# Decode attention: score biases summed in PSUM, one matmul for the page offsets, and every page load issued by SyncE

### Which function is being tuned?

```python
k_past = cache_k[l][page_table].reshape(b_s, past, N_HEADS, HEAD_DIM)
v_past = cache_v[l][page_table].reshape(b_s, past, N_HEADS, HEAD_DIM)
f_past = cache_logf[l][page_table].reshape(b_s, past, N_HEADS)
...
F = jnp.cumsum(jnp.concatenate([f_past, logf], axis=1), axis=1)
# fox_block: s = q.k * scale + (F at the query - F at the key), masked, softmax, times v
attn = fox_block(q, k_all, v_all, F[:, past:], F, kpos[past:], kpos)
```

### Which lines change?

All 512 page loads are issued by SyncE, in order of steps, without a loop: the table's index is now a constant in the program, the register read of the page's number stays. GpSimd issues none. The loops of the other engines are unrolled too. The bias of a step is summed by two matmuls into the score's own PSUM bank ahead of the score matmuls; the offset of all later pages is one matmul for a half (`sum_after`) and is added when the scores are evacuated. The row's maximum is taken in parts, one for each step. The second half's biases are prepared during the first half's value steps. The ring keeps four steps.

```diff
-        def load_pages(eng, sequences, loaded):
-            eng.wait_ge(table_loaded, 32)
-            for half in range(2):
-                for kind, cache in enumerate((io["cache_k"], io["cache_v"])):
-                    rows = cache[0].rearrange("n t h d -> t n (h d)")
-                    with eng.Fori(0, ITERS) as j:
-                        for k in range(RING):
-                            eng.wait_ge(page_free[k], j + ((half * 2 + kind) * ITERS + 1))
-                            for b in sequences:
-                                for g in range(PG):
-                                    at = j * (RING * PG) + ((half * HB + b) * NPAGE + k * PG + g)
-                                    page = eng.value_load(table[0:1, bass.ds(at, 1)], min_val=0, max_val=cache.shape[1] - 1)
-                                    eng.dma_start(pages[:, k, b, g], rows[:, bass.ds(page, 1)].rearrange("t n c -> t (n c)")).then_inc(loaded[k], 16)
+        def load_step(eng, n):
+            half, kind, st = n // (2 * STEPS), n // STEPS % 2, n % STEPS
+            cache = (io["cache_k"], io["cache_v"])[kind]
+            rows = cache[0].rearrange("n t h d -> t n (h d)")
+            if n >= RING:
+                eng.wait_ge(page_free[n % RING], n // RING)
+            for b in range(HB):
+                for g in range(PG):
+                    at = (half * HB + b) * NPAGE + st * PG + g
+                    page = eng.value_load(table[0:1, at:at + 1], min_val=0, max_val=cache.shape[1] - 1)
+                    eng.dma_start(pages[:, n % RING, b, g], rows[:, bass.ds(page, 1)].rearrange("t n c -> t (n c)")).then_inc(page_loaded[n % RING], 16)
...
-            load_pages(sp, range(0, HB // 2), page_loaded_sp)
+            sp.wait_ge(table_loaded, 32)
+            for n in range(4 * STEPS):
+                load_step(sp, n)
...
-            load_pages(pool, range(HB // 2, HB), page_loaded_pool)
...
+                    for i in range(PG):
+                        page = st * PG + i
+                        last = nc.vector.tensor_scalar(s[:, page * PAGE:(page + 1) * PAGE], sc[:, g % 2, i * PAGE:(i + 1) * PAGE], after[:, page:page + 1], None, ALU.add)
+                        last.then_inc(sc_evac, 1)
+                    dve.wait_ge(sc_evac, (g + 1) * PG)
+                    nc.vector.tensor_reduce(max_parts[:, st:st + 1], cols, AX_X, ALU.max).then_inc(max_chain, 1)
...
-                nc.vector.tensor_reduce(shift[:], s[:], AX_X, ALU.max).then_inc(dve_chain, 1)
...
+                nc.vector.tensor_reduce(shift[:], max_parts[:], AX_X, ALU.max, negate=True).then_inc(shift_ready, 1)
...
+            def sum_after(half):
...
+                nc.tensor.matmul(after_ps, lf_spread[:], later_page[:], start=True, stop=True).then_inc(after_done, 1)
...
+            def score(half, st):
+                g = half * STEPS + st
+                if g >= 2:
+                    pe.wait_ge(sc_evac, (g - 1) * PG)
+                for i in range(PG):
+                    nc.tensor.matmul(sc[:, g % 2, i * PAGE:(i + 1) * PAGE], lf_rows[:, st * PG + i], later[:], start=(i == 0), stop=False)
```

More of the change, by code:

```diff
@@ L1659, in phase_decode @@
     STEPS = NPAGE // PG
-    ITERS = STEPS // RING
     PAST = NPAGE * PAGE
-    LOADED = HB // 2 * PG * 16
+    LOADED = HB * PG * 16
     R = HB * H * DS
+    SETUP_ZERO = 3
+    SETUP_TURNED = 6
+    LF_TURN_AFTER = 3
+    LF_SUM_AFTER = 7
     with ExitStack() as ctx:
@@ L1669, in phase_decode @@
         lf_rows = m.sb("lf_rows", [P, NPAGE, R])
+        lf_total = m.sb("lf_total", [P, H])
+        lf_spread = m.sb("lf_spread", [P, R])
+        in_block = m.sb("in_block", [P, HB])
+        later_parts = m.sb("later_parts", [P, HB, NPAGE])
+        later_page = m.sb("later_page", [P, NPAGE])
         after = m.sb("after", [P, NPAGE])
@@ L1677, in phase_decode @@
         new_t = m.sb("new_t", [NS, R])
+        max_parts = m.sb("max_parts", [P, STEPS + 1])
         shift = m.sb("shift", [P, 1])
@@ L1701, in phase_decode @@
         misc = m.ps("misc", [P, 512])
-        tot_ps, new_ps, pn_ps = misc[:, 0:NPAGE], misc[:, 32:64], misc[0:NS, 64:192]
+        after_ps, new_ps, pn_ps = misc[:, 0:NPAGE], misc[:, 32:64], misc[0:NS, 64:192]
         hm_ps, sel_ps = misc[:, 192:200], misc[:, 200:264]
@@ L1707, in phase_decode @@
         table_loaded = m.sem("table_loaded")
-        page_loaded_sp = [m.sem(f"page_loaded_sp{k}") for k in range(RING)]
-        page_loaded_pool = [m.sem(f"page_loaded_pool{k}") for k in range(RING)]
+        page_loaded = [m.sem(f"page_loaded{k}") for k in range(RING)]
         page_free = [m.sem(f"page_free{k}") for k in range(RING)]
@@ L1712, in phase_decode @@
         masks = m.sem("masks")
-        consts = m.sem("consts")
+        later_built = m.sem("later_built")
+        new_masks_built = m.sem("new_masks_built")
         setup = m.sem("setup")
@@ L1717, in phase_decode @@
         lf_ready = m.sem("lf_ready")
-        tot_done = m.sem("tot_done")
+        lf_chain = m.sem("lf_chain")
+        spread_ready = m.sem("spread_ready")
+        after_done = m.sem("after_done")
         after_ready = m.sem("after_ready")
-        bias_done = m.sem("bias_done")
-        bias_evac = m.sem("bias_evac")
         new_done = m.sem("new_done")
+        new_evac = m.sem("new_evac")
         kt_done = m.sem("kt_done")
@@ L1727, in phase_decode @@
         sc_evac = m.sem("sc_evac")
+        max_chain = m.sem("max_chain")
         shift_ready = m.sem("shift_ready")
@@ L1734, in phase_decode @@
         pt_copied = m.sem("pt_copied")
+        inv_chain = m.sem("inv_chain")
         o_picked = m.sem("o_picked")
-        dve_chain = m.sem("dve_chain")
         out_done = m.sem("out_done")
@@ L1772, in _ @@
         def _(pool):
[L1773 to L1778, removed]
             pool.wait_ge(table_loaded, 32)
@@ L1784, in _ @@
             chain.link(nc.gpsimd.memset(later[:], 1.0))
-            chain.link(nc.gpsimd.affine_select(out=later[:], in_=later[:], compare_op=ALU.is_ge, fill=0.0, base=-1, pattern=[[-1, PAGE]], channel_multiplier=1))
+            nc.gpsimd.affine_select(out=later[:], in_=later[:], compare_op=ALU.is_ge, fill=0.0, base=-1, pattern=[[-1, PAGE]], channel_multiplier=1).then_inc(later_built, 1)
             ms, us = mask_s[:].rearrange("p (b t) -> p b t", b=DB), upto_s[:].rearrange("p (b t) -> p b t", b=DB)
@@ L1791, in _ @@
             chain.link(nc.gpsimd.affine_select(out=us, in_=us, compare_op=ALU.is_ge, fill=0.0, base=0, pattern=[[DS, DB], [1, DS]], channel_multiplier=-1))
-            nc.gpsimd.affine_select(out=us, in_=us, compare_op=ALU.is_ge, fill=0.0, base=0, pattern=[[-DS, DB], [0, DS]], channel_multiplier=1).then_inc(consts, 1)
-            load_pages(pool, range(HB // 2, HB), page_loaded_pool)
+            nc.gpsimd.affine_select(out=us, in_=us, compare_op=ALU.is_ge, fill=0.0, base=0, pattern=[[-DS, DB], [0, DS]], channel_multiplier=1).then_inc(new_masks_built, 1)
         @block.scalar
@@ L1797, in _ @@
             for half in range(2):
[L1798 to L1804, removed]
+                for st in range(STEPS):
+                    g = half * STEPS + st
+                    if g >= 2:
+                        act.wait_ge(sc_done, g - 1)
+                    for b in range(HB):
+                        act.wait_ge(kt_done, g * 8 + 2 * b + 1)
+                        nc.scalar.activation(k_t[:, g % 2, b, 0:2].rearrange("p c t -> p (c t)"), kt[:, 2 * b % 4], ACT.Copy).then_inc(kt_evac_act, 1)
                 act.wait_ge(shift_ready, half + 1)
                 nc.scalar.activation(probs_new[:], s[:, PAST:], ACT.Exp, bias=shift[:], accum_out=sums[:, STEPS:STEPS + 1]).then_inc(exp_new, 1)
[L1807 to L1811, removed]
+                for st in range(STEPS):
+                    g = half * STEPS + st
+                    if g >= RING:
+                        act.wait_ge(pt_done, g - RING + 1)
+                    nc.scalar.activation(probs[:, g % RING], s[:, st * STEP:(st + 1) * STEP], ACT.Exp, bias=shift[:],
+                                         accum_out=sums[:, st:st + 1]).then_inc(exp_done, 1)
         @block.vector
@@ L1817, in _ @@
             start.link(nc.vector.memset(q_blocks[:], 0.0))
-            start.link(nc.vector.memset(after[:, 0:1], 0.0))
             for half in range(2):
                 tokens = ident[0:NS, half * HB * DS:(half + 1) * HB * DS].rearrange("p (b q) -> p b q", b=HB)
[L1821 to L1824, removed]
+                last = nc.vector.tensor_copy(sel[:, half].rearrange("p (b h q) -> p b h q", b=HB, h=H),
+                                             tokens.unsqueeze(2).to_broadcast([NS, HB, H, DS]))
@@ new lines, in _, with lf_copy @@
+            start.link(last)
+            start.link(nc.vector.tensor_copy(head_sel[:].rearrange("p (b h q) -> p b h q", b=HB, h=H),
+                                             ident[0:H, 0:H].unsqueeze(1).unsqueeze(3).to_broadcast([H, HB, H, DS])))
+            assert start.n == SETUP_ZERO
```

(270 more changed lines are left out.)

6 lines of the change are left out of this document (added).

### Where does the old version spend its time?

The page is one execution under the profiler, slowest core; times in us unless marked ns, Lnnn a source line. Parts: engine busy times, 40 slices in busy tenths (PEclk is TensorE's granted clock), DMA queues, the critical chain, the costliest instruction groups (busy, mean ns, idle before and its releaser), DMA issues. The chain is left out here.

```text
span 3808.1 us, 52765 instructions
## 1 busy us (share of the span) xinstructions
PE 3488.4 (92%) x18932; PEld 2413.4 (63%) x18932; DVE 1710.7 (45%) x2708; ACT 1174.9 (31%) x1611; POOL 1196.8 (31%) x1146
## 2 busy tenths in 40 slices
PE   7999999796966999999999999999799999978998
PEld 5777777672814555656565656565367777757887
DVE  3222221251516556555655555555244353445554
ACT  4221221040314445454545454554410000000110
POOL 0000000133333566666666666666500000000000
PEclk9999999796977999999999999999899999989999
DMA  4222332399884121212121212100212111136765
GB/s 147 96 93 102 119 110 78 137 353 353 295 323 99 25 45 34 45 34 45 34 45 34 46 34 45 34 17 12 85 54 77 44 44 55 55 101 186 207 212 163
DMA packets 215996, 392.36 MB, mean 103 GB/s; under 512 B 60135, under 2 KB 102120, under 8 KB 213775
## 3 DMA queue, kind: packets, MB, share of 16 engines
q1 hardware_dynamic: 195079, 322.22, 27.2%
q0 software_dynamic: 20768, 68.17, 4.8%
HBM read 288.50 MB, written 101.99 MB: 103 GB/s over the span
## 5 line engine op out<-in xcount | busy, mean ns | idle before, releaser
L928 DVE TENSOR_REDUCE at_max_parts<-at_mx 128x1 f32<-128x512 f32 (+3 forms) x1152 | 731.4, 646 | 498.3 <-PE at_mx L997 428.9
L802 POOL TENSOR_TENSOR at_pair_sum<-at_probs 128x1024 f32<-128x1024 f32 x224 | 532.0, 2375 | 428.5 <-ACT at_probs L852 428.5
L852 ACT ACTIVATE at_probs<-at_st,at_gap 128x1024 f32<-128x1024 f32 x448 | 497.5, 1112 | 526.9 <-PE at_st L1029 525.9
L1049 PE MATMUL at_o_ps<-at_probs,at_v 128*64 128x512 f32 (+3 forms) x2304 | 544.9, 584 | 0.0
L1028 PE MATMUL at_st<-at_q_all,at_k_all 128*128 128x512 f32 (+3 forms) x1152 | 477.4, 414 | 0.0
L997 PE MATMUL at_mx<-at_k_one,at_q_top 67*128 67x512 f32 (+3 forms) x1152 | 454.0, 395 | 8.7 <-DVE at_max_parts L928 5.9
L1029 PE MATMUL at_st<-at_q_one,at_k_one 67*128 67x512 f32 (+3 forms) x1152 | 439.6, 382 | 0.0
L1028 PEld LDWEIGHTS at_st<-at_q_all,at_k_all 128*128 128x128 f32 x1152 | 218.5, 190 | 225.9 <-ACT at_probs L852 108.7
L93 PE MATMUL ga_acc<-ga_h_high,ga_w_high 128*128 128x512 f32 x768 | 312.3, 407 | 22.5 <-DVE ga_h_low L1293 21.0
L94 PE MATMUL ga_acc<-ga_h_low,ga_w_high 128*128 128x512 f32 x768 | 308.7, 402 | 0.0
L95 PE MATMUL ga_acc<-ga_h_high,ga_w_low 128*128 128x512 f32 x768 | 308.4, 402 | 0.0
(11 more groups left out here) (302 smaller groups left out, 4974.5 us busy)
## 6 DMA issues: line engine op xcount, KB each, us to landing
dc_pages<-in_cache_k_dram SPq DMA_DIRECT2D x128, 256.0 KB, 6.0
dc_pages<-in_cache_k_dram POOLq DMA_DIRECT2D x128, 256.0 KB, 5.7
dc_pages<-in_cache_v_dram SPq DMA_DIRECT2D x128, 256.0 KB, 7.1
dc_pages<-in_cache_v_dram POOLq DMA_DIRECT2D x128, 256.0 KB, 5.7
pj_x<-in_x_prompt_dram SPq DMA_DIRECT2D x32, 512.0 KB, 3.7
scratch_h_t<-pj_h_t SPq DMA_DIRECT2D x8, 2048.0 KB, 9.9
at_q_raw<-scratch_q_t SPq DMA_DIRECT2D x128, 128.0 KB, 3.0
at_k_raw<-scratch_k_t SPq DMA_DIRECT2D x64, 256.0 KB, 4.1
```

The lines of the kernel that those rows point to most:

```text
L802: chain.link(nc.gpsimd.tensor_tensor(pair, first, second, ALU.add))
L852: nc.scalar.activation(probs[:, s % RING], st[:, s % 2], ACT.Exp, bias=bias).then_inc(exp_done, 1)
L928: nc.vector.tensor_reduce(max_parts[:, b % AHEAD, t, c:c + 1], mx[:, bank_of["unit", k] % 2, 0:width], AX_X, ALU.max).then_inc(bank_done, 1)
L1049: last = nc.tensor.matmul(o_ps[half * HD:(half + 1) * HD, b % 2, at:TILE], v[:, h % 2, 4 * c + own], probs[:, s % RING, half, at:TILE], st ...
```

### What were the times without the change?

| what | value |
| --- | --- |
| time, median of 3 runs | 3808.41 us (3807.77 to 3811.89) |
| the profiled execution's own time | 3809.71 us |
| its span | 3808.1 us |
| TensorE busy | 3488.4 us (92%) |
| VectorE busy | 1710.7 us (45%) |
| page loads issued by SyncE / by GpSimd | 256 / 256, 256 KB each |
| median from issue to landing: keys by SyncE, by GpSimd | 6.0 us, 5.7 us |
| the same for values | 7.1 us, 5.7 us |

### What did the forecast say?

SyncE's issuing was to bound decode: first load at 720, 511 periods of 1.13 us, some 12 us to the end, store near 1310 instead of 1145.22. That is 164 us more: 3973 us, 8 times in 10 between 3935 and 4010.

### What happened to the run time?

The edit cost 4.2% of the run time.

The changed kernel takes 3968.14 us (median, 3965.7 to 3970.79); the kernel before, on the same chip, 3808.9 us. The ratio is 1.0419, 95% interval [1.0403, 1.0436]: slower by 159 us.

A forecast was written before the change was run, and what follows sets the result against it.

The forecast's parts named there:

- Before, the page transfers bound the key and the value steps: Decode's key and value steps before the change: DMA at 387 GB/s, a 256 KB page in 0.68 us, eight in 5.4 us.
- One issuer could not keep up: SyncE's issuing in decode: 1.23 us a load before; with all 512 loads, 9 us a step against 5.4 us of transfer.
- A constant index takes 0.08 to 0.1 us off a load and leaves about 1.13 us: SyncE's work per page load: the shorter register operation and its gap go, leaving an estimated 1.13 us a load.
- First load at 720, last at 1297, some 12 us to the end, store near 1310: Decode's timeline: 511 periods of 1.13 us are 577 us; result's store near 1310 instead of 1145.22, 164 us more.
- What the change removes or adds elsewhere lies off the path: Decode outside issuing: removed bias passes, long maximum and load stops, and added bias matmuls and evacuations, do not count.
- TensorE at a lower clock may add a few us: TensorE in decode: idling between steps, it runs at a lower clock, which may add a few us.
- The rival: Decode's loads: issuing under 0.68 us leaves transfers the bound, 347 us at 387 GB/s, about 3758 us; chance of faster 0.06.

### Why was the prediction right?

The prediction was 3973 us, between 3935 and 4010; measured were 3968.14 us. The main cause of the loss is the issuing of 512 page loads by one engine: a load cost SyncE 1.124 us of its own instructions, while its 256 KB take 0.65 us at the 405 GB/s that the same queue reached without the table reads, so decode took as long as its issues. A step's eight loads took 9.0 us to issue, where TensorE needs 5.95 us for a key step once pages come in time. Three runs show it, beside the kernel before at 3807.04 us: with the loads shared by SyncE and GpSimd again and the rest of the change kept, the kernel took 3754.02 us; with all loads on SyncE but constant page numbers in place of the table read and its register instructions, 3756.43 us; with the loads alone moved to SyncE in the old kernel, 4018.4 us (timed once).

- *Before, the page transfers bound the key and the value steps.* Right for the value steps, where TensorE waited for pages; wrong for the key steps, and harmless by luck. The kernel before, two key steps of TensorE four steps apart, its waits for pages, and the longest of SyncE's waits for slots:

```profile
996.05 1.93 PE L1969 MATMUL dc_sc<-dc_k_t,dc_q_blocks 128*32 128x256 f32 x32
...
1017.79 1.93 PE L1969 MATMUL dc_sc<-dc_k_t,dc_q_blocks 128*32 128x256 f32 x32
...
PE dc_o L2001 <- DMA dc_pages<-in_cache_v_dram: 45.2, 19, 4.0
...
SPq L1753 <- DVEq L1869: 68.5, 15, 30.0
```

The score matmuls of a step start at 996.05 us and those of the fourth step behind it at 1017.79, 5.4 us a step, with TensorE busy 20.00 of 20.00 us from 1000 to 1020 us; among its waits there is none for a key page. So TensorE set the pace there, and its 5.4 us a step happened to be the 5.4 us in which the transfers move eight pages at 387 GB/s. Eight issues of 1.124 us, 9.0 us, are beyond either, so the forecast did not suffer.

- *One issuer could not keep up.* Right. In the changed kernel the rate was 231 to 237 GB/s in key and value steps, SyncE never waited for a free slot, and TensorE waited 202.6 us for pages. That one issuer's instructions set this, and not its queue, was only argued from durations in the prediction; the run with constant page numbers shows it, with 405 GB/s on the same queue. The Trainium skill (DMA: Bandwidth & Descriptors, Issuing engines are not separate DMA queues) says that issuing from several engines saves only the sequencer's time, which is usually small beside the DMA. The first half agrees: 405 GB/s from one engine, 411 from two in the like stretch. The second does not hold here: 1.124 us of issuing against the 0.65 us in which the queue moves a page.
- *A constant index takes 0.08 to 0.1 us off a load and leaves about 1.13 us.* Right: 1.124 us, against 1.205 us with the loop's index when SyncE issued all loads of the old kernel (waits for slots left out), 0.08 us less. The estimate came from one register operation and one gap read in the old trace.
- *First load at 720, last at 1297, some 12 us to the end, store near 1310.* Measured 719.53, 1293.85, 10.65 us and 1304.50. Of the 5.5 us between, 3 us come from the period, 1.4 from the end, and the rest from the start and from rounding up to 1310.
- *What the change removes or adds elsewhere lies off the path.* Right for this kernel, as SyncE's loads ran from 719.53 to 1293.85 us without a wait. It is not small by itself: with two issuers the same parts make the kernel 53 us faster than before (ratio 0.9862, interval 0.9845 to 0.9878). The traces point to the stops of the loads behind the bias passes: SyncE's longest wait for a slot in the key steps was 30.0 us before (the last line above) and 4.4 us with two issuers. No run parts these stops from the other pieces.
- *TensorE at a lower clock may add a few us.* It added none over the kernel before. The granted clock was 0.63 in value steps (960 to 1000 us), between the levels of 1.2 and 2.4 GHz, but TensorE was waiting for pages there. The last 16 matmuls of the value steps, which lie on the path, took 3.64 us at a granted clock of 0.50 (the level of 1.2 GHz) behind 5.71 us of idling, but in the kernel before they took 3.64 us too. With two issuers they took 1.92 us at 1.00.
- *The rival: unrolled issuing under 0.68 us, transfers bound, decode's end near 1095, 3758 us.* It did not come true for loads with a table read. Its price was met with constant page numbers, where SyncE is faster than the transfers: the store went out at 1095.12 us and the time was 3756.43 us. That is in part luck. The rival has 347 us for the loads, all at 387 GB/s, and leaves 28 us for what follows; measured were 358.9 us from the first load to the end of the last, as TensorE set the pace of the key steps, and 17.9 us from there to the store.

### What carries over to other kernels?

A queue of loads has two rates: what the transfers allow and what the issuing engine can start. Read the second as the distance between issues in a stretch where the engine waits for nothing, and compare it with the bytes of one DMA over the best rate of the trace; where an address is read from a table, that distance can be three times the length of the DMA instruction itself. Before loads move from two issuers to one, multiply that distance by all of them; when several good parts come with one such move, time them apart, as here a gain of 53 us lay under a loss of 214 us (3968.14 against 3754.02 us).

### What was not expected?

- The DMA share misleads when the engines are not full. It was 0.77 to 0.79 at 235 GB/s, which in proportion would put the limit near 305 GB/s (235 / 0.77), but the same queue carried 405 GB/s at 1.05. A share of 0.77 is no proof that the transfers are nearly the bound.
- The full rate itself was higher in the faster kernels: 405 GB/s with one issuer and constant pages and 411 GB/s with two, against 387 GB/s in the kernel before, at shares of 1.04 and 1.05 in all three. No run here was made to find why.
- With the issuing out of the way, TensorE binds the key steps and the transfers the value steps. With constant page numbers a key step takes TensorE 5.95 us, against 5.4 us in the kernel before. The difference is the time of the added bias matmuls, which take 0.54 us of a step (786.63 to 787.17 us). They cost nothing under 9 us of issuing, but some 17 us over the 32 key steps once TensorE is the limit, an estimate from these rows.
